# Expert stage: selection in blocks of 32 slots, scores three blocks ahead, tile ends after three dots of the next tile

## What was changed

The selection of a block of 32 slots is the unit now. While block b of a tile runs, TensorE makes queries and scores of the block three ahead (a quarter of the block's queries at a time, at slots 0, 7, 14 and 21 of the block, scores at slot 27), VectorE selects the block two ahead, and the Exp and the normalisation of the block one ahead are made, into the next tile where need be. The copies `ix` and `ga` are gone. Before the first dot of a layer two blocks are selected, and one normalised. ScalarE goes by two slots instead of four. Next tile's `hT` is waited for at slot 32. The first three dots of the next tile are issued before the sums of the present tile are taken out of PSUM, and `x` of the next tile is loaded behind the store of the present one.

```diff
-    GROUP = 4
-    FIRST_SIDE = 24
+    GROUP = 2
     DIAGS = 8
-    QUERY_AT, SCORE_AT = (2, 22, 42, 62), (8, 28, 48, 68)
+    NORMALISE_AT = 12
+    QUERY_EVERY, SCORES_AT = 7, 27
+    MOVE_QUERIES, MOVE_SCORES = 12, 14
+    AHEAD = 3
     ident = k["ident"]
     BLOCKS, HB = 4, PH // 4
+    BS = SLOTS // BLOCKS
...
+        def block_on(n, m, b, ahead):
+
+
+            if b + ahead < BLOCKS:
+                return n * BLOCKS + b + ahead, b + ahead
+            return (None, None) if m is None else (m * BLOCKS + b + ahead - BLOCKS, b + ahead - BLOCKS)
...
             def sync_step(sp, i, n, m, n_seg):
-                sp.dma_start(x[:, :], tile(xs, i)).then_inc(x_in, 16)
                 if m is not None:
                     sp.wait_ge(q_mm, m * BLOCKS)
                     sp.dma_start(hT[:, :, :], h_feat[:, :, bass.ds((i + 1) * P, P)]).then_inc(hT_in, 16)
                     sp.wait_ge(dotted, n * SLOTS + SLOTS)
                     sp.dma_start(h[:, :], tile(h_tok, i + 1)).then_inc(h_in, 16)
-                sp.wait_ge(finished, n * 3 + 3)
+                sp.wait_ge(finished, n * 3 + 6)
                 sp.dma_start(tile(xs, i), x[:, :]).then_inc(stored, 16)
                 sp.wait_ge(stored, n * 16 + 16)
                 pass_waits(sp, passed)
+                if m is not None:
+                    sp.dma_start(x[:, :], tile(xs, i + 1)).then_inc(x_in, 16)
...
             def pool_step(pool, i, n, m, n_seg):
 
-                pool.wait_ge(ix_ready, n + 1)
                 for j in range(RING, SLOTS):
+                    if j % BS == 0:
+                        pool.wait_ge(selected, n * BLOCKS + j // BS + 1)
+                        pass_waits(pool, passed)
                     pool.wait_ge(summed, n * SLOTS + j - RING + 1)
                     pass_waits(pool, passed)
-                    gather(pool, j, ix)
+                    gather(pool, j)
...
             def tensor_first(pe):
-                for b in range(BLOCKS):
-                    queries(pe, 0, b)
-                    key_scores(pe, 0, b)
+                pe.wait_ge(hT_in, 16)
+                for b in range(3):
+                    if b == 2:
+                        pe.wait_ge(q_moved, 1)
+                    for g in range(QB):
+                        query(pe, b, b, g)
+                    if b == 2:
+                        pe.wait_ge(s_moved, 1)
+                    key_scores(pe, b, b)
 
             def tensor_step(pe, i, n, m, n_seg):
                 for o in range(SLOTS):
+                    at, tb = block_on(n, m, o // BS, 3)
                     pe.wait_ge(spread, n * SLOTS + o + 1)
+                    if o == 0:
+                        pe.wait_ge(finished, n * 3 + 2)
                     for half in range(2):
                         last = pe.matmul(sums[half][:, :], spread_w[o % DIAGS][:, :],
                                          ring[o % RING][:, D + half * 512:D + half * 512 + 512],
                                          start=(o == 0), stop=(o == SLOTS - 1))
                     last.then_inc(summed, 1)
-                    if m is not None and o in QUERY_AT:
-                        queries(pe, m, QUERY_AT.index(o))
-                    if m is not None and o in SCORE_AT:
-                        key_scores(pe, m, SCORE_AT.index(o))
+                    if at is not None:
+                        g = o % BS
+                        if g == 0:
+                            if o // BS == 1:
+                                pe.wait_ge(hT_in, m * 16 + 16)
+                            pe.wait_ge(q_moved, at - 1)
+                        if g % QUERY_EVERY == 0 and g // QUERY_EVERY < QB:
+                            query(pe, at, tb, g // QUERY_EVERY)
+                        if g == SCORES_AT:
+                            pe.wait_ge(s_moved, at - 1)
+                            key_scores(pe, at, tb)
...
             def scalar_step(sc, i, n, m, n_seg):
-                side = iter(()) if m is None else select_scalar(sc, m)
-                sc.wait_ge(ga_ready, n + 1)
                 for g in range(SLOTS // GROUP):
+                    b, at_g = g * GROUP // BS, g % (BS // GROUP)
+                    at, tb = block_on(n, m, b, 3)
+                    if at_g == 0:
+                        sc.wait_ge(chose, (n * BLOCKS + b) * 3 + 3)
                     cols = slice(g * GROUP, (g + 1) * GROUP)
                     sc.wait_ge(dotted, n * SLOTS + (g + 1) * GROUP)
                     sc.activation(ge[:, cols], dots[:, cols], ACT.Gelu).then_inc(bent, 1)
@@ -2205,21 +2225,26 @@
                         if o >= DIAGS:
                             sc.wait_ge(summed, n * SLOTS + o - DIAGS + 1)
                         sc.activation(spread_w[o % DIAGS][:, :], ident[:, :], ACT.Copy, scale=w[:, o:o + 1]).then_inc(spread, 1)
-                    if g % 5 in (1, 3) and g < 20:
-                        next(side, None)
-                for _ in side:
-                    pass
-                if m is not None:
-                    exponentials(sc, m)
+                    if at is not None and at_g == MOVE_QUERIES:
+                        sc.wait_ge(q_mm, at + 1)
+                        sc.wait_ge(s_mm, at - 1)
+                        move_queries(sc, at, tb)
+                    if at is not None and at_g == MOVE_SCORES:
+                        sc.wait_ge(topped, at - 1)
+                        move_scores(sc, at, tb)
+                    if at_g == 4:
+                        after, ab = block_on(n, m, b, 1)
+                        if after is not None:
+                            exponentials(sc, after, ab)
...
+            def dot(dve, n, j):
+                before = (n + k["tiles_gathered"]) * (16 * (SLOTS // RING + (j % RING < SLOTS % RING)))
+                if j == 0:
+                    dve.wait_ge(h_in, n * 16 + 16)
+                dve.wait_ge(gathered[j % RING], before + 16 * (j // RING + 1))
+                if j or not isinstance(n, int) or n:
+                    dve.wait_ge(dotted, n * SLOTS + j)
+                dve.tensor_tensor_reduce(junk[:, :], ring[j % RING][:, 0:D], h[:, :], 1.0, 0.0, ALU.mult,
+                                         ALU.add, dots[:, j:j + 1]).then_inc(dotted, 1)
 
             def vector_first(dve):
-                for _ in select_vector(dve, 0):
-                    pass
-                normalise(dve, 0)
+                dve.sem_inc(finished, 3)
+                for b in range(2):
+                    for _ in select_vector(dve, b, b):
+                        pass
+                normalise(dve, 0, 0)
+                for j in range(AHEAD):
+                    dot(dve, 0, j)
 
             def vector_step(dve, i, n, m, n_seg):
 
-                dve.wait_ge(selected, (n + 1) * BLOCKS)
-                dve.tensor_copy(ix[:, :], chosen[:, :]).then_inc(ix_ready, 1)
-                dve.wait_ge(chose, n * 3 + 3)
-                dve.tensor_copy(ga[:, :], prob[:, :, :].rearrange("p h n -> p (h n)")).then_inc(ga_ready, 1)
-                dve.wait_ge(ix_ready, n + 1)
-                dve.wait_ge(ga_ready, n + 1)
-                dve.wait_ge(h_in, n * 16 + 16)
-                side = iter(()) if m is None else select_vector(dve, m)
-
-                before = [(n + k["tiles_gathered"]) * (16 * (SLOTS // RING + more)) for more in range(2)]
-                for j in range(SLOTS):
-                    dve.wait_ge(gathered[j % RING], before[j % RING < SLOTS % RING] + 16 * (j // RING + 1))
-                    if j:
-                        dve.wait_ge(dotted, n * SLOTS + j)
-                    dve.tensor_tensor_reduce(junk[:, :], ring[j % RING][:, 0:D], h[:, :], 1.0, 0.0, ALU.mult,
-                                             ALU.add, dots[:, j:j + 1]).then_inc(dotted, 1)
-                    if j >= FIRST_SIDE:
-                        next(side, None)
-                        next(side, None)
-                for _ in side:
-                    pass
+                for b in range(BLOCKS):
+                    at, tb = block_on(n, m, b, 2)
+                    side = iter(()) if at is None else select_vector(dve, at, tb, n * SLOTS + b * BS + GROUP)
+                    after, ab = block_on(n, m, b, 1)
+                    for j in range(b * BS, b * BS + BS):
+                        if j >= AHEAD:
+                            dot(dve, n, j)
+                        if j - b * BS == NORMALISE_AT and after is not None:
+                            normalise(dve, after, ab)
+                        for _ in range(2 if (j - b * BS) % 2 else 1):
+                            next(side, None)
+                    for _ in side:
+                        pass
+                if m is not None:
+                    for j in range(AHEAD):
+                        dot(dve, m, j)
                 dve.wait_ge(ag_in, 16 * (n_seg + 1))
                 dve.wait_ge(summed, (n + 1) * SLOTS)
                 for half in range(2):
                     cols = slice(half * 512, half * 512 + 512)
```

(135 more changed lines are left out.)

26 lines of the change are left out of this document (9 added, 17 removed).

## The computation

```python
def peer(h, wq, sub_keys, u, v):
    B, T, D = h.shape
    xs = h.reshape(-1, PEER_BLOCK, D)

    def block(xb):
        q = (xb @ wq).reshape(PEER_BLOCK, PEER_HEADS, 2, PEER_QDIM // 2)
        s = jnp.einsum("thpc,hpnc->thpn", q, sub_keys).astype(jnp.float32)
        sv, si = lax.top_k(s, PEER_TOPK)
        cand = sv[:, :, 0, :, None] + sv[:, :, 1, None, :]
        cand_idx = si[:, :, 0, :, None] * N_KEYS + si[:, :, 1, None, :]
        top_s, top_pos = lax.top_k(cand.reshape(PEER_BLOCK, PEER_HEADS, PEER_TOPK * PEER_TOPK), PEER_TOPK)
        idx = jnp.take_along_axis(cand_idx.reshape(PEER_BLOCK, PEER_HEADS, PEER_TOPK * PEER_TOPK), top_pos, axis=-1)
        gate = jax.nn.softmax(top_s, axis=-1).astype(xb.dtype)
        ue = jnp.take(u, idx, axis=0)
        ve = jnp.take(v, idx, axis=0)
        act = jax.nn.gelu(jnp.einsum("thkd,td->thk", ue, xb), approximate=False)
        return jnp.einsum("thk,thkd->td", gate * act, ve)

    return lax.map(block, xs).reshape(B, T, D)
```

## Baseline

| what | value |
|---|---|
| time, median of 3 runs | 6073.38 us (6064.6 to 6077.46) |
| profiled execution | 6069.08 us, span 6067.3 us |
| TensorE, VectorE, ScalarE, GpSimd busy | 78%, 54%, 23%, 24% of the span |
| gathers (queue 0) | 184320 packets, 1342.26 MB, 53.9% of 16 DMA engines' span |
| products with the diagonals, L2157 | 5120 instructions (four a slot), 2464.6 us busy |
| dots, L2344 | 1280, 1226 ns each |
| gathers, L2101 | 1280, 11.8 us from issue to landing |
| queries, L2136 | 2560 instructions, 299.5 us busy |
| first layer: first gather / first dot / end of first tile | 1799.0 / 1859.0 / 2181.5 us |
| tile ends before the last three of the first layer | from 2181.5 to 3215.3 us, three intervals |

### Profiler output for the unedited kernel

How to read it: one execution, slowest core, us unless ns; L and a number is a source line. 1 busy time by engine, 2 the same in 40 slices (tenths; PEclk the granted TensorE clock), 3 DMA queues, 4 the chain that set the end, 5 groups by cost and what they waited for, 6 DMA issues and landing times. The chain is left out here.

```text
span 6067.3 us, 90383 instructions
## 1 busy us (share of the span) xinstructions
PE 4727.6 (78%) x32848; PEld 2665.0 (44%) x32848; DVE 3254.0 (54%) x6982; ACT 1367.2 (23%) x4068; POOL 1478.9 (24%) x1404
## 2 busy tenths in 40 slices
PE   8698888896746878787877877597863887878776
PEld 1244788786433334343433433254632434434332
DVE  0333555553546757576675754473335665757544
ACT  0102333331012222222222222212401222222222
POOL 0000000000003434344443444200000443434443
PEclk9799999998868999899998999898786999999898
DMA  8444222225657999899999999733125999999998
GB/s 337 150 114 138 68 77 66 66 81 156 206 213 302 411 383 414 365 417 419 380 418 371 420 399 420 283 112 88 59 104 205 376 410 385 412 386 408 406 420 345
DMA packets 548602, 1696.99 MB, mean 280 GB/s; under 512 B 69282, under 2 KB 345042, under 8 KB 378708
## 3 DMA queue, kind: packets, MB, share of 16 engines
q0 software_dynamic: 184320, 1342.26, 53.9%
q1 hardware_dynamic: 309204, 312.50, 15.8%
q10 hardware_dynamic: 54656, 36.81, 1.9%
HBM read 1587.52 MB, written 103.96 MB: 279 GB/s over the span
## 5 line engine op out<-in xcount | busy, mean ns | idle before, releaser
L2157 PE MATMUL pe_sum<-pe_ring,pe_spread 128*128 128x512 f32 x5120 | 2464.6, 638 | 737.1 <-ACT pe_spread L2207 737.0
L2344 DVE CUSTOM_DVE_ANT_0 pe_junk<-pe_ring,pe_h 128x1024 f32<-128x1024 f32 x1280 | 1569.5, 1226 | 1166.0 <-DMA pe_ring<-in_experts,pe_ix 1133.5
L2157 PEld LDWEIGHTS pe_sum<-pe_ring,pe_spread 128*128 128x128 f32 x5120 | 1015.2, 204 | 2139.2 <-issue 1184.6
L2101 POOL DMA_INDIRECT pe_ring<-in_experts,pe_ix x1180 | 1323.8, 1122 | 1895.1 <-PE pe_sum L2157 1682.6
L2199 ACT ACTIVATE pe_ge<-pe_dots 128x4 f32<-128x4 f32 x320 | 65.7, 205 | 2282.0 <-DVE pe_dots L2344 2282.0
L2101 POOL DMA_INDIRECT pe_ring<-in_experts,pe_chosen x100 | 99.7, 997 | 1303.5 <-DVE pe_chosen L2305 1183.8
L2207 ACT ACTIVATE pe_spread<-ident,pe_w 128x128 f32<-128x128 f32 x1280 | 410.0, 391 | 30.0 <-ACT pe_w L2202 1.2
L2136 PE MATMUL pe_pq<-pe_hT,pe_wq 128*128 128x128 f32 x2560 | 299.5, 279 | 49.4 <-DMA pe_hT<-scratch_h_feat 49.4
L2136 PEld LDWEIGHTS pe_pq<-pe_hT,pe_wq 128*128 128x128 f32 x2560 | 298.4, 196 | 65.9 <-DMA pe_hT<-scratch_h_feat 38.8
L2202 ACT ACTIVATE pe_w<-pe_ga,pe_ge 128x1 f32<-128x1 f32 x1280 | 273.0, 284 | 10.7 <-ACT pe_ge L2199 0.4
L898 POOL COPY rk_value<-rk_raw 128x256 f32<-128x256 f32 x24 | 9.6, 400 | 1042.0 <-POOLq L62 601.2
(11 more groups left out here) (297 smaller groups left out, 4998.0 us busy)
## 6 DMA issues: line engine op xcount, KB each, us to landing
ada_w<-in_ada_w SPq DMA_DIRECT2D x24, 2048.0 KB
rk_raw<-scratch_parts SPq DMA_DIRECT2D x48, 512.0 KB, 4.9
scratch_parts<-pj_o SPq DMA_DIRECT2D x42, 512.0 KB, 3.7
pe_ring<-in_experts,pe_ix POOLq DMA_INDIRECT x1180, 11.8
pe_wq<-in_peer_wq SPq DMA_DIRECT2D x16, 1024.0 KB, 14.1
scratch_mb<-rk_mbo SPq DMA_DIRECT2D x48, 256.0 KB, 3.1
gc_w<-in_gla_w_in SPq DMA_DIRECT2D x24, 512.0 KB, 4.3
rs_map<-scratch_mb SPq DMA_DIRECT2D x22, 512.0 KB, 9.2
```

The lines of the kernel that those rows point to most:

```text
L2101: pool.indirect_dma_start(ring[j % RING][:, :], None, table, bass.IndirectOffsetOnAxis(ap=index[:, j:j + 1], axis=0)).then_inc(gathered[j ...
L2157: last = pe.matmul(sums[half][:, :], spread_w[o % DIAGS][:, :], ring[o % RING][:, D + half * 512:D + half * 512 + 512], start=(o == 0), st ...
L2344: dve.tensor_tensor_reduce(junk[:, :], ring[j % RING][:, 0:D], h[:, :], 1.0, 0.0, ALU.mult, ALU.add, dots[:, j:j + 1]).then_inc(dotted, 1)
```

## On the chip

New time over old: 0.9751, so faster.

The kernel after takes 5916.68 us (median of 4 runs, 5913.95 to 5920.9) against 6068.99 us for the kernel before in the same comparison: 152 us less, ratio 0.9751, 95% interval 0.9735 to 0.9768. The profiled execution of after has a span of 5916.5 us (before: 6067.3).

What follows compares the result with a forecast made beforehand. The prediction took the expert stage to be bound inside a tile by the DMA of its gathers. Savings of 65 and 95 us, less 15 for imperfect overlap, gave 145 us and 5928 us, range 5895 to 5970.

Steps and rivals of the forecast that it cites:

- The start: At each layer's start, two blocks selected ahead bring the first dot some 40 us earlier; 65 us saved over two layers.
- The head of a tile: At each later tile's head, waits for hT and one-piece queries go: about 12 us in each of eight intervals, 95 us.
- Pairs: On ScalarE, going by two slots makes twice as many Gelus: a small cost without its own figure, partly hidden by the ring.
- The rival: On TensorE, pairs break up work, clock falls from 0.94 to 0.70, time about 6255 us; chance of slower 0.04.
- Costs on ScalarE: On ScalarE, twice as many Gelus and an Exp between Gelus in each block, with table changes: small costs, no separate figure.

## Review

### Why the prediction was right, and where it was not

The forecast was 5928 us (5895 to 5970), 145 us faster; 5916.7 us was measured, 152 us faster. The sum came out, but one of its two gains was too small, the other too large and read from one tile end that was not like the rest, and a cost had the wrong sign. That the total was met within 7 us is in part luck: the errors made up for each other.

**The main cause.** The expert stage is bound by the DMA of its gathers: 1.05 MB each at some 419 GB/s, 2.5 us a slot, share 1.01. The change makes no gather cheaper; it fills the times in which the DMA ran dry. There were two main ones: the start of each layer (DMA share 0.50 over 70 us before, 0.99 after) and the head of each later tile (82 us of empty DMA before in 60 us behind each of eight tile ends, 31 us after). By the tile ends of a version without the three deferred dots, 96 us were saved up to the first tile ends of the two layers and 62 us in the eight intervals between tile ends. Inside a tile there was little to gain: over 200 us of each of the first four tiles the rate was 412 to 418 GB/s before and 419 to 420 after. The Trainium skill (DMA: Bandwidth & Descriptors, "Where 436 GB/s comes from") puts the ceiling of the ports at 435 GB/s; this trace agrees: it comes to 419 to 421 GB/s in a full stretch and to 424 at most over 10 us.

**The start: right in kind, too small.** The prediction took the first dot to come 40 us earlier and 65 us to be saved over two layers, by the empty DMA. In the first layer the first dot came at 1812.1 us instead of 1850.2, 38 us earlier (the 1859.0 us given above for the kernel before is its eighth dot). When the first dot of the kernel after was held back by 40.3 us in each layer, it lost 84.6 us. The kernel before with its queries moved 20 slots later and with ScalarE by pairs of slots, but with the old start, took 5982.3 us, 66 us more than the kernel after and 68.5 us more than the kernel after without deferred dots. Against the latter its intervals between tile ends are the same within 0.5 us each, and all of the difference, 76 us by the tile ends, lies up to the two first tile ends. So the start by itself is worth 68 to 76 us, about half of the whole gain and its largest part; what the spread queries give and the new selection costs in the first tiles is counted in. The rest of the 96 us, about 20, came with the later queries and the pairs.

**The head of a tile: right kind of place, wrong wait, over-sized.** The prediction gave 12 us in each of eight intervals, 95 us in all, to the wait for hT (11.4 us) and to the 64 query products in one piece (10.3 us), as one tile end showed them. That is the step that failed. The wait for hT stood at that one tile end of eight. At every one of them TensorE stood 10.8 to 17.9 us for the first diagonals of the new tile, which there came only behind the sums of the old tile, the copies of the selection and the first four dots. This wait does not vanish: 117.6 us in all before, 80.2 us after. The queries in one piece stood behind six of the eight, mostly with 7.3 us. The kernel before with nothing but its queries moved from slot 2 to slot 22 took 6030.2 us, 38 us less, not 95; its intervals fell from 340.8 and 337.0 to 335 us, not to 328. Query products in one piece instead of in quarters cost the kernel after 18 us. The eight intervals together lost 79 us as they stand, and 62 us where no dot was deferred.

**Pairs: wrong sign.** ScalarE makes the diagonals for two slots at a time instead of four. The prediction counted these pairs among the small costs on ScalarE (twice the Gelus), which the ring would hide. With fours the kernel after takes 5956.1 us, 39 us more; pairs alone, put into the kernel before with its queries 20 slots later, save 48 us. In a pair the first slot waits for one more dot instead of for three, so its ring buffer is free earlier, and a gather lies 17.5 us between issue and landing instead of 12.4: at 2.5 us each, seven instead of five are in the queue, 5 us more to live on when no sum is made. 5 us in eight intervals make 40 us, and against fours the eight intervals of the kernel after are 39 us shorter in all. In the kernel before they are 32 of the 48 us; the other 16 lie up to the first tile ends. That this cushion is the whole of it was argued from the landing times and not isolated. Two other effects of the same edit were not separated from it. The first diagonals of a tile need two dots and not four, so TensorE stands less at the head of a tile, over eight of them 80.2 us instead of 109.9 in the kernel after and 94.6 instead of 117.2 in the kernel before with late queries. And the granted clock is higher with pairs as well (0.923 over the whole execution against 0.900 with late queries and fours, 0.930 against 0.901 in the kernel after), so a quicker TensorE may have a share. No run had one of the three without the others.

**The rival: went the other way.** The way to the slower side was a clock that falls because TensorE's work comes in smaller pieces. It rose: over 1800 to 3700 us the granted clock was 0.97 after and 0.92 before.

**Costs on ScalarE: small.** An Exp in each block instead of one a tile brings 40 loads of the Exp table where there were 10, each 1283 ns, and 43 back to the Gelu, where there were 10. The Trainium skill (ScalarE: Activation LUTs, "What ACT_TABLE_LOAD costs") gives the same 1283 ns, and its rule ("Table sets: the hidden batching unit") is to batch by table set. That the kernel goes against this rule seems to cost little, as ScalarE is busy 27% and inside a tile the DMA share stays 1.01; its cost was not measured by itself.

**The deferral of the tile end: nothing.** The prediction gave it no term, and with no dot ahead the kernel took 5913.8 us against 5916.7. At the tile end looked at, the three dots wait 8.1 us for h anyway, and then hold up the sums for TensorE.

| step | predicted | measured |
|---|---|---|
| start of two layers | 65 us | 85 us lost by a first dot 40 us later; 76 us between old and new start with equal intervals |
| eight intervals between tile ends | 95 us | 79 us; 62 us with no dot deferred |
| of these, late hT and queries | in the 95 us | 38 us alone |
| of these, queries in quarters | in the 95 us | 18 us |
| pairs | a small cost | 39 us (taken out of after), 48 us (put into before) |
| deferral | no term | 3 us the other way, within the spread |

The parts overlap, as each fills what another leaves empty, and so need not add up to 152.

### What to carry to other kernels

Where a ring of gathers is bound by the DMA, count not only the buffers but how many of them are in the queue: the time from issue to landing over the time of one gather. A buffer that waits for its group to be complete is taken from that queue, and it can be missed where the consumer stops, though in the steady state the DMA share looks perfect (1.01 with pairs and with fours here). What was lost before the first dot of this DMA-bound stage was lost one for one. And before a stall is priced as the wait that the trace names, look at every place for which it is to be counted: here the wait for hT stood at one tile end of eight, and another wait of 10.8 to 17.9 us at all of them.

### What was not expected of the hardware

The granted clock was higher when TensorE's products came in groups of 8 instructions with short gaps instead of 16 with longer ones, at the same work: 0.923 over the execution against 0.899, between the two kernels with late queries that differ in this alone. In the trace of the kernel before, a burst of 16 products behind 1.5 us of idle or less takes 7.13 us (granted clock 1.00, the upper level, 2.4 GHz). Behind about 2.8 us of idle some still take 7.13 us, and more of them take 8.5 to 8.83 us; over one of 8.83 us the granted clock was 0.81, so a part of it ran at the lower level, 1.2 GHz. With pairs a burst of 8 behind 1.3 us takes 3.70 us. What decides between the two times of a burst of 16 stays open.
